# Moving TensorE's operands ahead of later weight copies around three norms, and loading x, norm weights and masks sooner, in a two-block layer on eight cores

## The chip, the cores and the metric

The kernel runs on the eight NeuronCores of one Trainium2 chip, each working alone on its own 128 of the 1024 tokens. The metric is the device time of the slowest core in microseconds. The engines are named as in the profile: PE (TensorE; PEld is its weight load), DVE (VectorE), ACT (ScalarE), POOL (GpSimd), and SP, which issues the weight loads.

## What is computed

Two layers in a row on one sequence, all in float32. Of the reference, cut to the parts that matter here:

```python
# first block
h = rmsnorm(x, norm1_w); proj = h @ w_in
o_a = gated_delta_rule(qa, ka, va, g, beta)          # linear attention, 4 heads
o_b = dilated_attention(qb, kb, vb)                  # softmax attention, 8 heads
x = x + concat([o_a, o_b]) @ w_out                   # unit o1
h = rmsnorm(x, norm2_w)                              # first norm here
u = causal_dwconv(h @ w_up, ffn_conv_w)              # units gu, 3 taps
x = x + (silu(gate) * up) @ w_down                   # unit d1
x = rmsnorm(x, final_norm_w)
# second block
proj = rms_norm(x, norm1_g) @ w_in                   # second norm; units sig, val, vv, uu
mix = concat([spatial_gating(...), conformer_conv(...)])   # a 31-tap convolution
x = x + mix @ w_out                                  # unit o2
f = square(relu(rms_norm(x, norm2_g) @ w_ff1))       # third norm; units f1
x = rms_norm(x + f @ w_ff2, final_g)                 # unit f2
```

## The kernel before

**The weight stream.** All weights come as 206 chunks of 512 KB (`raw`). SP loads a chunk; ACT copies it to a rounded high part (`whi`, tile wh, L1024); DVE subtracts to get the low part (`wlo`, tile wl, L1289); PE multiplies high by high, low by high and high by low (`mm`). wh and wl hold four chunks, so `whi` of chunk n waits for the product of chunk n-4. Up to chunk 43 raw has two slots, from chunk 44 on eight. The units: chunks 36 to 43 are K and V of attention (unit V ends with 43), 44 to 51 o1, 52 to 95 gu (eleven units of four), 96 to 117 d1, 118 to 133 sig, val, vv, uu, 134 to 141 o2, 142 to 173 f1 (eight of four), 174 to 205 f2.

**The halo.** Besides its 128 tokens a core computes 32 earlier ones (the halo) up to the second block's convolution. Their products (`hm`) take the raw chunk straight, two chunks to a stage. A load into a slot waits for `wlo` and, where there is one, for `hm` of the chunk that lay there.

**Orders.** Each engine runs its stages in an order that a planner (`Plan`) fixes before the program is written. It keeps a time per stage and a list of needs (`self.needs`), takes for each engine the ready stage with the longest way to the end, and writes five lists. The waits in the program are written by hand beside it; a stage that is late holds up everything behind it on its engine.

**Attention.** `V` (L1101) are four evictions of V by ACT; `sc` (L2028, L2023) scores by PE; `max` (L1533) adds the mask on DVE; `exp` (L1165), `norm`, `tr`, `pt`, `pv`, `ahi_` and `alo_` (L1549) follow. `masks` is the load of the masks from POOL's queue. `ol 7` (L1523) is the last stage of the linear attention, `alo_ 3` that of the softmax attention.

**A norm.** With number r (2, 4, 5): `res` (L1558, L1562) adds the product to x, which lies in xt; `hx` (L1318) multiplies by the norm's weight, which lies in wide (one of five, two slots); `tn` (L1819) transposes on PE; `hhi` (L1056) and `hlo` (L1337) split the result; parts 0 and 1 are the core's own tokens, part 2 the halo. The factor of the norm (`sq`, `var`, `root`, `rt`) is applied only to the product's result. `xown` loads x, `wide n` the n-th norm weight, `zeroz` (L925) clears a margin, `sguload` loads the gating weights, `w34` (L945) multiplies two norm weights: all of them are on POOL.

**The gate/up stage.** For unit g: `um`, `uh` (L1192, L1194, ACT) evict; `ut` (L1832, L1834, PE) transposes; `tap1` (L1201, ACT), `tap3` (L1570, DVE), `silu_g` (L1207, ACT), `glu` (L1003, L1004, POOL), `ahi` (L1212, ACT), `alo` (L1009, POOL). `ut g` waits for `tap3 g-1`, `tap1 g` for `alo g-2`, since two units share the buffers. POOL's list mixes them with 74 `diag` (L951), each of which builds a 128x128 diagonal of a tap for the second block's convolution, which PE does as products.

**f1.** `relu g` (L1222) evicts; two banks alternate, so unit g+2 begins only when `relu g` is done. `relu 0` waits for `root 5` and `rt 5`.

Of the kernel before, what the change touches and what calls it, by code (L numbers as in the profile page):

```python
# [24 lines left out]
P = 128  # L25
D = 1024
# [4 lines left out]
HALO = 32  # L31
# [61 lines left out]
LAST = {}  # L93
# [142 lines left out]
class Plan:  # L236


    def __init__(self):
        self.needs, self.engine, self.busy, self.rank, self.family = {}, {}, {}, {}, {}  # L240
        self.phase_one()
        self.delta_rule()
        self.attention()
        self.dense()
        self.place()

    def put(self, engine, busy, *stage, after=()):
# [201 lines left out]
    def attention(self):  # L449
        put = self.put  # L450
        last = self.done(("V", 0))
        put("pool", 3.0, "masks", 0, after=[last])
        for t in ATT_ORDER:
# [50 lines left out]
    def dense(self):  # L504
# [3 lines left out]
        put("pool", 2.0, "zeroz", 0, after=free)  # L508
        put("pool", 2.0, "xown", 0, after=free)
        for i in range(5):  # L510
            put("pool", 1.0, "wide", i, after=free if i < 2 else [("hx", i, 1 if i == 3 else 2)])
        put("pool", 3.0, "sguload", 0, after=[("alo_", 3), ("ol", 7)])
# [175 lines left out]
def program(nc, a_in, out):  # L688
    plan = Plan()
    ctx = ExitStack()  # L690
    with ctx:
        def sb(name, shape, dt=F32, where=ctx):
            return where.enter_context(nc.sbuf_tensor(name, shape, dt))
# [63 lines left out]
        ctx2 = ctx  # L757
        xt = [sb("xt_own", [P, D]), sb("xt_halo", [HALO, D])]
        wide = sb("wide", [P, 2, D])
        HOh, HOl = sb("HOh", [P, KT, OWN], F32R), sb("HOl", [P, KT, OWN], F32R)  # L760
        HOf = sb("HOf", [P, KT, HALO])
        acth, actl, actf = sb("acth", [P, FF2, OWN], F32R), sb("actl", [P, FF2, OWN], F32R), sb("actf", [P, FF1, HALO])
        sgt, sgbias = sb("sgt", [P, GH, P]), sb("sgbias", [P, GH, P])
        twice = sb("twice", [P, HALO])
        diag = sb("diag", [P, len(PE_TAPS), P])
        junk = [sb("junk_own", [P, D]), sb("junk_halo", [HALO, D])]
# [125 lines left out]
        def _(pool):  # L892
# [16 lines left out]
            for stage in plan.order["pool"]:  # L909
# [11 lines left out]
                elif name in ("zeroz", "xown", "sguload"):  # L921
                    pool.wait_ge(*at("alo_", 3))
                    pool.wait_ge(*at("ol", 7))
# [9 lines left out]
                elif name == "wide":  # L933
                    if a < 2:
                        pool.wait_ge(*at("alo_", 3))
                        pool.wait_ge(*at("ol", 7))
                    else:
                        pool.wait_ge(*at("hx", a, 1 if a == 3 else 2))
# [56 lines left out]
                elif name == "masks":  # L995
                    pool.wait_ge(*at("mm", LAST["V", 0], 3))
                    for m in range(2):
# [1172 lines left out]
```

## Time and profile before

| | us |
|---|---|
| median of three runs | 805.5 (800.26 to 810.59) |
| the profiled execution | 802.11 |
| its span, slowest core (core 1) | 800.3 |
| spans of the eight cores | 793.0 to 800.3 |
| PE busy | 708.7 (89%) |
| DVE busy | 530.4 (66%) |
| ACT busy | 440.5 (55%) |
| POOL busy | 176.3 (22%) |

The span runs from the first to the last instruction of core 1; 1.8 us of the execution's time lie outside it. PE's busy time is modelled from pipelined products, so that 89% is the share in which products were under way, not in which the array ran at its best; the granted clock (PEclk, 1.00 for 2.4 GHz, 0.50 for 1.2 GHz) says at which of its two levels.

### The profile page before, as it was taken

To read this page: it belongs to the slowest core of one execution; us is meant where nothing else is said; L and a number is where in the kernel's file an instruction comes from. 1 tells how busy PE (TensorE), PEld (TensorE's weight loads), DVE (VectorE), ACT (ScalarE), POOL (GpSimd) and SP (SyncE) were. 2 spreads that over 40 slices of the span, in tenths; PEclk is the share of its full clock that TensorE was granted. 3 is DMA by queue.
4 is the path that set the end of the run, shared out by engine and by line. 5 is a ranking of instruction groups with operands and counts; after the bars stand their busy time and mean duration, and the time that the engine had idled before them with its cause. 6 is when DMAs were issued, how large, how long until landed. Compare 5 with 4: busy or idle time off the path is not lost.

```text
span 800.3 us, 13595 instructions; the slowest of 8 cores (793.0 to 800.3 us)
## 1 busy us (share of the span) xinstructions
PE 708.7 (89%) x5230; PEld 572.4 (72%) x5230; DVE 530.4 (66%) x944; ACT 440.5 (55%) x674; POOL 176.3 (22%) x239
## 2 busy tenths in 40 slices
PE   0899799999999999899797795899997997798996
PEld 0688668889998889778365564677766895677784
DVE  4647975877774434331664766679867776798886
ACT  6547824746433334321565564667755638677774
POOL 6700046006200001000001599964300000000000
PEclk9989989999999999999999898989997998899998
DMA  8442043323462115346213493567567753799893
GB/s 252 138 139 74 27 138 105 85 90 85 114 141 81 34 48 140 96 127 191 79 55 120 137 303 131 187 209 232 191 222 246 233 185 117 238 302 324 287 319 131
DMA packets 35967, 127.08 MB, mean 159 GB/s; under 512 B 4304, under 2 KB 4960, under 8 KB 35648
## 3 DMA queue, kind: packets, MB, share of 16 engines
q1 hardware_dynamic: 32112, 113.21, 44.0%
q0 software_dynamic: 3792, 13.01, 6.6%
q8 instruction: 42, 0.69, 0.3%
q14 instruction: 21, 0.17, 0.1%
HBM read 121.99 MB, written 4.21 MB: 158 GB/s over the span
## 4 chain that ended last, share of the span: by engine, by line
PE 70%; issue 9%; DVE 8%; POOL 5%; ACT 4%; DMA 4%; SPq 0%; POOLq 0%; ACTq 0%; DVEq 0%
PE PS L1711 12%; PE PS L1702 11%; PE PS L1771 7%; PE PS L1773 6%; PE PS L1772 6%; PE PS L1763 6%; PE PS L1659 4%; POOL diag L951 3%; PE PS L1730 2%; PE PS L1857 2%; DVE wl L1289 2%; DMA raw<-in_w 2%; DVE hl L1334 2%; ACT wh L1024 1%; DMA wide<-in_wide 1%
## 5 line engine op out<-in xcount | busy, mean ns | idle before, releaser
L1289 DVE TENSOR_TENSOR wl<-raw,wh 128x1024 fp32r<-128x1024 f32 x206 | 258.4, 1272 | 83.8 <-ACT wh L1024 81.3
L1024 ACT ACTIVATE wh<-raw 128x1024 fp32r<-128x1024 f32 x206 | 215.7, 1057 | 142.9 <-PE PS L1773 47.6
L1771 PE MATMUL PS<-hh,wh 128*128 128x512 f32 (+2 forms) x288 | 110.4, 383 | 6.0 <-DVE hl L1334 3.3
L1773 PE MATMUL PS<-hh,wl 128*128 128x512 f32 (+2 forms) x288 | 105.4, 366 | 0.0
L1772 PE MATMUL PS<-hl,wh 128*128 128x512 f32 (+2 forms) x288 | 105.3, 366 | 0.0
L1711 PE MATMUL PS<-wh,HOh 128*128 128x512 f32 x184 | 78.7, 428 | 8.7 <-DVE HOl L1337 4.7
L1711 PE MATMUL PS<-wh,HOl 128*128 128x512 f32 x184 | 76.1, 414 | 0.0
L1711 PE MATMUL PS<-wl,HOh 128*128 128x512 f32 x184 | 75.9, 412 | 0.0
L1771 PEld LDWEIGHTS PS<-hh,wh 128*128 128x128 f32 x288 | 56.9, 198 | 15.5 <-DVE hl L1334 3.7
L951 POOL TENSOR_SCALAR diag<-ident,par 128x128 f32<-128x128 f32 x74 | 64.1, 883 | 0.0
L1773 PEld LDWEIGHTS PS<-hh,wl 128*128 128x128 f32 x288 | 56.5, 196 | 9.1
L1772 PEld LDWEIGHTS PS<-hl,wh 128*128 128x128 f32 x288 | 56.9, 197 | 7.3
L1711 PEld LDWEIGHTS PS<-wh,HOh 128*128 128x128 f32 x184 | 37.1, 202 | 19.9 <-DVE wl L1289 7.8
L1711 PEld LDWEIGHTS PS<-wl,HOh 128*128 128x128 f32 x184 | 36.9, 200 | 8.9
L1711 PEld LDWEIGHTS PS<-wh,HOl 128*128 128x128 f32 x184 | 37.2, 202 | 7.8
L1570 DVE SCALAR_TENSOR_TENSOR glu<-PS,par,glu 128x158 f32<-128x158 f32 x88 | 28.5, 375 | 20.9 <-ACT glu L1201 20.1
L1763 PE MATMUL PS<-wh,hh 128*128 128x256 f32 x128 | 36.5, 285 | 0.9 <-DVE X L1365 0.9
L1702 PE MATMUL PS<-wh,acth 128*128 128x512 f32 x108 | 35.1, 406 | 2.2 <-DVE wl L1289 1.5
L1763 PE MATMUL PS<-wl,hh 128*128 128x256 f32 x128 | 36.0, 281 | 0.0
L1763 PE MATMUL PS<-wh,hl 128*128 128x256 f32 x128 | 36.0, 281 | 0.0
L1702 PE MATMUL PS<-wl,acth 128*128 128x512 f32 x108 | 33.9, 395 | 0.0
L1702 PE MATMUL PS<-wh,actl 128*128 128x512 f32 x108 | 33.8, 394 | 0.0
(342 smaller groups left out, 1298.6 us busy)
## 6 DMA issues: line engine op xcount, KB each, us to landing
raw<-in_w SPq DMA_DIRECT2D x206, 512.0 KB, 5.6
wide<-in_wide POOLq DMA_DIRECT2D x5, 512.0 KB, 5.2
X<-in_x SPq DMA_DIRECT2D x8, 256.0 KB, 6.9
X<-in_x SPq DMA_DIRECT2D x2, 1024.0 KB, 13.3
sqw<-in_x POOLq DMA_DIRECT2D x8, 256.0 KB, 4.3
l_s<-LT POOLq DMA_DIRECT2D x2, 1024.0 KB, 6.1
TT<-t_s POOLq DMA_DIRECT2D x8, 256.0 KB, 6.2
t_s<-TT POOLq DMA_DIRECT2D x2, 520.0 KB, 9.6
```

The lines of the kernel that those rows point to most:

```text
L951: nc.gpsimd.tensor_scalar(diag[:, a], ident[:], column(C_C31 + 4 * tap + q), None, ALU.mult).then_inc(s["diag"], 1)
L1024: A(wh[:, c % 4], raw(c), ACT.Copy).then_inc(s["whi"], 1)
L1289: TTo(wl[:, c % 4], raw(c), wh[:, c % 4].bitcast(F32), ALU.subtract).then_inc(s["wlo"], 1)
L1334: STT(hl[:, k], X[r][:, k], column(C_N1 + k), hh[:, k].bitcast(F32), ALU.mult, ALU.subtract).then_inc(s["hlo"], 1)
L1570: last = STT(g, PS[:, 5 + side, t * NQ + 2 - back:(t + 1) * NQ - back], column(w + (2 - back) * 2 * FF1), g, ALU.mult, ALU.add)
L1659: last = mm(heads(bank)[:, h], left[:, h], right[:, h], start=True, stop=True)
L1702: last = mm(PS[:, BANK[u][half], :], h[:, m], w[:, n % 4, half * HALF:(half + 1) * HALF], start=m == 0 and i == 0, stop=m == ROWS[u[0]] - ...
L1711: last = mm(PS[:, BANK[u][0], :], h[:, k], w[:, n % 4, cols], start=k == 0 and i == 0, stop=k == KT - 1 and i == 2)
L1763: last = mm(PS[:, BANK[u][t], cols], h[:, kk, tok], w[:, c % 4, wcut], start=k == 0 and m == 0, stop=kk == KT - 1 and m == 2, skip_group_c ...
L1771: mm(dst, wh[:, c % 4, cut], hh[:, k, cols], start=k == 0, stop=False)
L1772: mm(dst, wh[:, c % 4, cut], hl[:, k, cols], start=False, stop=False)
L1773: last = mm(dst, wl[:, c % 4, cut], hh[:, k, cols], start=False, stop=k == KT - 1)
```

## The change

The planner gets extra needs that only set the order (`order_only`); no wait in the program comes from them. For both V units, the fourth `whi` behind the unit's last chunk (so `whi 47` for the second) goes behind the last V eviction. Around the norms the first two `wlo` that follow (54 and 55, 120 and 121, 144 and 145) go behind `hlo` 0 and 1; at the first and third norm `sq` goes behind `hhi` 1; at the first, `res` of the halo goes behind `hlo 0`. xt and wide move in SBUF to where the linear attention's buffers lay, so that `xown`, `wide 0` and `wide 1` wait for `ol 7` alone and no longer for `alo_ 3`. `masks` waits for chunk 41's product, no longer for chunk 43's.

```diff
+        self.order_only()
         self.place()
+
+    def order_only(self):
+        def later(stage, *first):
+            self.needs[stage] += first
+        for a in range(2):
+            later(("whi", LAST["V", a] + 4), ("V", a, 3))
+        for r, w, unit, halo in ((2, 0, "o1", True), (4, 1, "d1", True), (5, 2, "o2", False)):
+            n = LAST[unit,] + 1
+            later(("wlo", n + 2), ("hlo", r, 0))
+            later(("wlo", n + 3), ("hlo", r, 1))
+            if r != 4:
+                later(("sq", r, 0), ("hhi", r, 1))
+            if r == 2:
+                later(("res", w, 2), ("hlo", r, 0))
...
-        put("pool", 3.0, "masks", 0, after=[last])
+        put("pool", 3.0, "masks", 0, after=[("mm", LAST["V", 0] - 2, 3)])
...
-        put("pool", 2.0, "xown", 0, after=free)
+        put("pool", 2.0, "xown", 0, after=[("ol", 7)])
...
-        xt = [sb("xt_own", [P, D]), sb("xt_halo", [HALO, D])]
-        wide = sb("wide", [P, 2, D])
...
+        sb("align", [P, 32])
+        xt = [sb("xt_own", [P, D]), sb("xt_halo", [HALO, D])]
+        wide = sb("wide", [P, 2, D])
...
-                    pool.wait_ge(*at("alo_", 3))
+                    if name != "xown":
+                        pool.wait_ge(*at("alo_", 3))
                     pool.wait_ge(*at("ol", 7))
...
                     if a < 2:
-                        pool.wait_ge(*at("alo_", 3))
                         pool.wait_ge(*at("ol", 7))
...
-                    pool.wait_ge(*at("mm", LAST["V", 0], 3))
+                    pool.wait_ge(*at("mm", LAST["V", 0] - 2, 3))
```

The planner's lists change more than these lines. Three places follow, each as it stands in the program of before and of the change. The lines of the changed program are 17 to 19 higher.

ACT at the start of attention: `X0<-PS` are the V evictions, `wh<-` the high copies (those from raw12 are chunks 46 to 51), `soft` the exponentials. Before:

```order
L1024 ACTIVATE wh<-raw12 128x1024 x2
L1101 ACTIVATE X0<-PS,rst 128x512
L1024 ACTIVATE wh<-raw12 128x1024 x2
L1101 ACTIVATE X0<-PS,rst 128x512
L1024 ACTIVATE wh<-raw12 128x1024 x2
L1101 ACTIVATE X0<-PS,rst 128x512 x2
L1165 ACT_TABLE_LOAD
L1165 ACTIVATE soft,ac<-soft,ac 128x1024 x2
```

and in the change:

```order
L1043 ACTIVATE wh<-raw12 128x1024
L1120 ACTIVATE X0<-PS,rst 128x512 x4
L1043 ACTIVATE wh<-raw12 128x1024 x5
L1184 ACT_TABLE_LOAD
L1184 ACTIVATE soft,ac<-soft,ac 128x1024 x2
```

All four evictions now stand in a row behind chunk 46's high copy, and five high copies stand between them and the first exponential. On PE the first scores moved from behind chunk 47's products to behind chunk 45's.

POOL from the masks to the second `glu`; before:

```order
L998 DMA maskm<-in_mask 128x1024 x2
L927 DMA xt_own<-in_xt 128x1024
L928 DMA xt_halo<-in_xt 32x1024
L941 DMA wide<-in_wide 128x1024
L925 MEMSET actf 128x22x2
...
L941 DMA wide<-in_wide 128x1024 x2
L945 TENSOR_TENSOR wide<-wide 128x1024
L951 TENSOR_SCALAR diag<-ident,par 128x128 x25
L1003 TENSOR_TENSOR actf<-glu 128x2x30
```

and in the change:

```order
L947 DMA xt_own<-in_xt 128x1024
L948 DMA xt_halo<-in_xt 32x1024
L960 DMA wide<-in_wide 128x1024 x2
L1017 DMA maskm<-in_mask 128x1024 x2
L945 MEMSET actf 128x22x2
...
L970 TENSOR_SCALAR diag<-ident,par 128x128 x10
L960 DMA wide<-in_wide 128x1024
L964 TENSOR_TENSOR wide<-wide 128x1024
L970 TENSOR_SCALAR diag<-ident,par 128x128 x24
L1022 TENSOR_TENSOR actf<-glu 128x2x30
```

The loads of x and of two norm weights moved ahead of the masks, ten diagonals ahead of the third norm weight's load, and the first `glu` stands behind 34 diagonals where it stood behind 25. The last diagonal stands ahead of `glu 4` in both; counted, `glu 3` stands behind 68 of them now and behind 62 before.

ACT behind the third norm, from its first split (HOh) to the second unit's eviction (relu2); before:

```order
L1040 ACTIVATE junk_own,small<-xt_own 128x1024
L1056 ACTIVATE HOh<-PS 128x512 x2
L1044 ACT_TABLE_LOAD
L1044 ACTIVATE small<-small 128x1
L1024 ACTIVATE wh<-raw12 128x1024 x2
L1024 ACTIVATE wh<-raw2 128x1024 x2
L1024 ACTIVATE wh<-raw12 128x1024
L1222 ACTIVATE relu2<-PS,small 128x512
L1024 ACTIVATE wh<-raw12 128x1024 x3
L1222 ACTIVATE relu2<-PS,small 128x512
```

and in the change:

```order
L1075 ACTIVATE HOh<-PS 128x512 x2
L1059 ACTIVATE junk_own,small<-xt_own 128x1024
L1043 ACTIVATE wh<-raw12 128x1024 x2
L1043 ACTIVATE wh<-raw2 128x1024 x2
L1043 ACTIVATE wh<-raw12 128x1024 x2
L1063 ACT_TABLE_LOAD
L1063 ACTIVATE small<-small 128x1
L1043 ACTIVATE wh<-raw12 128x1024 x2
L1241 ACTIVATE relu2<-PS,small 128x512 x2
```

The square root with its table load (`root 5`) moved from ahead of six high copies (146 to 151) to behind them, and `relu 0` from behind chunk 150's high copy to behind chunk 153's.

Elsewhere: on DVE at the first norm the list was `wlo 52 53 54`, `res`, `hx`, `res`, halo, `hlo 0`, and is now `wlo 52 53`, `res`, `hx`, `res`, `hx`, `hlo 0`, halo, `hx`, `hlo 1`, `wlo 54 55`; at the second norm `hlo` 0 and 1 moved ahead of `wlo` 120 and 121 and PE's halo stages `hm` 37 and 38 behind chunk 121's products; at the convolution's norm the square root `csd` moved ahead of `whi` 135 to 137 and `mlo` behind `wlo` 137; in d1 `hm` 27 and 28 moved behind chunk 101's products; in attention `wlo 51` moved from ahead of the first `max` to ahead of the fourth.

## Rows read from the trace of the kernel before

**Rows 1.** Waits of PE: line, releaser, us in total, times, longest
```profile
PE PS L1832 <- ACT umt L1192: 9.0, 3, 5.7
...
PE PS L1819 <- DVE hn_own L1318: 8.3, 3, 3.6
...
PE PS L2081 <- DVE cst L1614: 5.1, 1, 5.1
...
PE PS L1711 <- ACT relu L1222: 3.9, 3, 1.4
```

**Rows 2.** Timeline at attention's start: start us, us, engine, operation, xcount [idle before <-releaser]
```profile
367.30 1.06 ACT L1024 ACTIVATE wh<-raw 128x1024 fp32r<-128x1024 f32 x1 [8.21 <-PE PS L1763]
...
385.12 1.25 ACT L1101 ACTIVATE X<-PS,rst 128x512 f32<-128x512 f32 x2
...
391.67 1.15 ACT L1165 ACTIVATE soft<-soft,ac 128x1024 f32<-128x1024 f32 x1 [4.00 <-DVE ac L1540]
...
379.79 1.23 DVE L1289 TENSOR_TENSOR wl<-raw,wh 128x1024 fp32r<-128x1024 f32 x1 [4.48 <-ACT wh L1024]
...
389.94 0.68 DVE L1533 CUSTOM_DVE_ANT_0 soft<-PS,maskm 128x512 f32<-128x512 f32 x1 [3.46 <-issue]
...
386.42 1.98 PE L2028 MATMUL PS<-X,qh 128*64 128x512 f32 x4 [2.36 <-ACT X L1101]
```

**Rows 3.** Timeline of DVE, end of the linear-attention output
```profile
329.35 0.69 DVE L1523 TENSOR_TENSOR mixl<-v,mixh 128x512 fp32r<-128x512 f32 x1 [0.82 <-ACT mixh L1162]
```

**Rows 4.** Timeline of POOL from the masks to the end of the diagonals
```profile
378.90 1.06 POOL L998 DMA_DIRECT2D maskm<-in_mask  x2 [57.95 <-PE PS L1763]
...
446.64 0.53 POOL L941 DMA_DIRECT2D wide<-in_wide  x1 [4.68 <-DVE hn_halo L1318]
...
450.66 2.36 POOL L945 TENSOR_TENSOR wide<-wide 128x1024 f32<-128x1024 f32 x1 [3.48 <-DMA wide<-in_wide]
...
453.01 22.56 POOL L951 TENSOR_SCALAR diag<-ident,par 128x128 f32<-128x128 f32 x25
...
505.33 7.89 POOL L951 TENSOR_SCALAR diag<-ident,par 128x128 f32<-128x128 f32 x7
...
514.18 3.49 POOL L951 TENSOR_SCALAR diag<-ident,par 128x128 f32<-128x128 f32 x6
...
525.30 0.31 POOL L1003 TENSOR_TENSOR actf<-glu 128x60 f32<-128x60 f32 x1
```

**Rows 5.** Timeline of DVE and PE around the first norm
```profile
440.94 0.69 DVE L1318 TENSOR_TENSOR hn_own<-xt_own,wide 128x512 f32<-128x512 f32 x1 [0.39 <-DMA wide<-in_wide]
...
438.29 0.61 PE L1702 MATMUL PS<-wl,mixh 128*128 128x512 f32 x2
...
444.77 0.76 PE L1711 MATMUL PS<-wh,HOh 128*128 128x512 f32 x1 [2.42 <-DVE HOl L1337]
```

**Rows 6.** Timeline of PE in the gate/up stage, two transposes
```profile
519.64 1.06 PE L1832 MATMUL PS<-twice,uht 64*128 64x32 f32 x8 [2.85 <-ACT umt L1192]
...
531.75 0.63 PE L1832 MATMUL PS<-twice,uht 64*128 64x32 f32 x8 [0.54 <-ACT umt L1192]
```

**Rows 7.** Chain that ended last, gate/up stage and d1: start us, us, what
```profile
543.43 5.78 PE PS L1711 x24
...
598.27 5.40 DMA raw<-in_w
```

**Rows 8.** Timeline of PE behind the second norm
```profile
613.00 1.29 PE L1721 MATMUL PS<-raw,HOf 128*32 128x128 f32 x20 [0.57 <-ACT HOf L1058]
```

**Rows 9.** Timeline of ACT at the convolution's norm
```profile
667.27 1.28 ACT L1240 ACT_TABLE_LOAD   x1
```

**Rows 10.** Timeline of PE and ACT behind the third norm
```profile
690.69 0.76 PE L1711 MATMUL PS<-wh,HOh 128*128 128x512 f32 x1 [2.31 <-DVE HOl L1337]
...
701.71 0.67 ACT L1222 ACTIVATE relu<-PS,small 128x512 f32<-128x512 f32 x1
```

**Rows 11.** Windows: start:end length, busy us of PE, PEld, DVE, ACT, POOL, PEclk, DMA, GB/s
```profile
692.00:696.00 4.00, 4.00 (x11) 3.02 (x11) 1.22 (x1) 1.06 (x1) 0.00 (x0) 0.50 0.28 113
```

More of the change, by code:

```diff
@@ L508, in dense @@
         put("pool", 2.0, "zeroz", 0, after=free)
-        put("pool", 2.0, "xown", 0, after=free)
+        put("pool", 2.0, "xown", 0, after=[("ol", 7)])
         for i in range(5):
-            put("pool", 1.0, "wide", i, after=free if i < 2 else [("hx", i, 1 if i == 3 else 2)])
+            put("pool", 1.0, "wide", i, after=[("ol", 7)] if i < 2 else [("hx", i, 1 if i == 3 else 2)])
         put("pool", 3.0, "sguload", 0, after=[("alo_", 3), ("ol", 7)])
```

## The prediction

> **What bounds the kernel now.** I read the page first: PE has products under way for 89% of the span, so what can be won is mostly what PE loses in its waits and at half clock. Then PE's waits [rows 1]: three kinds of them lie where the change works. The transposes of the gate/up stage wait 9.0 us for evictions, 5.7 at the longest. The transposes of the three norms wait 8.3 us for DVE. Transposes at the convolution's norm wait 5.1 us, and f1's products wait 3.9 us, in three waits, for an eviction by ACT. Then I followed each in the timeline.
>
> At attention's start [rows 2] the last V product ends at 378.4 (chunk 47's high copy runs right behind it, its low copy at 379.79), but ACT spreads the four evictions between high copies, the last pair from 385.12 to 386.4. PE's first scores start at 386.42, the first masked maximum at 389.94, the first exponential at 391.67. The masks were asked for at 378.90 [rows 4].
>
> At the first norm [rows 5] o1's last products start at 438.29 and end at 438.9; `hx` starts at 440.94, having waited for the norm weight's load, and gu's first product starts at 444.77, so PE is without products of the stream for 5.9 us.
>
> In the gate/up stage POOL sets the pace [rows 4]: from 453.01 to 525.30 it has no gap, and `glu` and `alo` queue behind diagonals. That hurts PE twice over: it waits for what comes late, and then runs at half clock. The transpose of unit 5 starts at 519.64, that of unit 6 at 531.75 [rows 6], 12.1 us apart, where a unit needs 8.4 (four chunks at 1.4 us, [rows 7]: 24 products, which are four chunks, in 5.78, plus two halo stages and the transpose, some 2.8).
>
> **Part A, attention's start.** The masks' wait moves from chunk 43's products to 41's. `whi 45`, which waits for chunk 41, starts at 367.30 [rows 2], so the masks are asked for 11.4 us earlier and are there. Evictions in a row take 1.25 / 2 each: from 378.7 to 381.2. The scores then start at 381.2, since PE has done chunks 44 and 45 by then. They took 3.5 us before and end by 384.7 at the latest. On ACT `whi` 47, 48, 49 follow until 384.2 (1.0 each); 50 and 51 wait for chunks 46 and 47, which now run behind the scores: PE ends them at about 384.4 and 385.8, ACT 51 at 386.8. With a table load of 1.28 [rows 9] the first exponential starts at 388.1, against 391.67: 3.6 us sooner. `wlo 51` now stands ahead of the fourth `max` and costs that one a low copy, but followed to the third exponential I still find 3.5. The ends: half of it lost behind DVE, -1.8; or the whole way of the maximum, 389.94 to 383.1, kept, -6.8. I take **-3.5**. The softmax chain behind it keeps its order but for `hm 3`, so the 3.5 reach `alo_ 3`.
>
> **Part B, x and norm weights.** They are asked for behind `ol 7`, which ends at 330.0 [rows 3], 100 us sooner, so the first `hx` waits for no load. The loads (three transfers of 512 KB and one of 128 KB) meet the two-slot weight stream there. A chunk lasts 5.6 us on PE in that stretch and is multiplied some three chunks after its copy, so I cost them at nothing; if that cover failed, one late chunk would cost the time of one landing, 5.4 [rows 7], and once. POOL's queue now has the second norm weight wait for the first ahead of the masks: both are long there by 367.3. With the low copy 54 gone, the halo's `res` behind `hlo 0` and no load in the way, the chain behind the last product is `res` 0.7, `hx` 0.7, transpose 0.7, `hhi` 0.6, `hlo` 0.7 and five hand-overs: 3.4 us against 5.9, so -2.5. But this is not yet a term, since POOL decides what PE gets of it.
>
> **Part C, POOL.** Ten diagonals now stand ahead of the third norm weight's load and run from 434.9 to 444 or so (before Part A's shift), while POOL used to be idle. The load then follows `hx` of the halo, at 445.1 for 446.64, and lands 4 us later as before, and `w34` takes 2.36 [rows 4]: the eleventh diagonal starts at 451.5, where the first started at 453.01. `glu 3` stood behind 62 diagonals, three `glu` and three `alo`, and started at 513.2 (505.33 + 7.89, [rows 4]): 60.2 us, of which 53.3 are diagonals, 0.86 each. Now 58 are left: 49.9 + 6.9 = 56.8, so it starts at 508.3, 4.9 sooner. From there unit 5's transpose follows at the same distance. Unit 6's then comes at PE's own rate, 8.4 us later and not 12.1, because POOL is through with the diagonals at 514 and not at 525. That would be 4.9 + 3.7 = 8.6; I take **-7.5**, since four waits of 2 to 4 us of PE remain ahead of it and one may still pull the clock down. The ends: diagonals dearer in their new place, -2; no half clock at all, -11. Behind unit 6 the stage runs at PE's rate in both.
>
> Here a rule of the Trainium skill speaks against the change. First the rows: seven diagonals took 7.89 us (1.13 each) while DVE ran low copies, six took 3.49 (0.58 each) while it ran taps that read PSUM [rows 4]. "SBUF — State Buffer" (Who interferes with whom) says that a DVE instruction with two SBUF inputs contends with a GpSimd instruction that reads SBUF, and the two do not share but exclude each other. By it the ten early diagonals, which meet `wlo`, `hx` and `hlo`, take 11.3 us instead of 9, still ahead of the load at 445.1 or 1 us behind; and the low copies 52 and 53 and `hx`, which PE waits for, would each be held up by up to half a diagonal. The first of the rivals is this mechanism.
>
> **Part D, second norm.** `hlo` goes ahead of `wlo` 120 and 121, and chunk 118's products ahead of the halo stages; before, PE waited 0.57 for the halo's eviction and then did the halo at half clock first [rows 8]. The wait goes and some more of the stage behind, but `whi 126` now stands ahead of the sigmoid and its load is issued some 6 us later: ends -0.5 and -1.6, **-1.0**.
>
> **Part E, convolution's norm.** The square root's table load starts at 667.27 behind three high copies [rows 9]; now it starts at 664.4, so the 5.1 us wait [rows 1] shrinks by about 3. What is late next is `mlo 0`, now behind `wlo 137`: o2's first product at 671.6 for 672.4. Ends +0.7 (more of it at half clock) and -3.0; **-0.5**.
>
> **Part F, third norm.** `hhi` no longer waits for `sq`, nor `hlo` for two low copies: from 690.69 [rows 10] to 689.15, **-1.5**. PE runs at half clock there (0.50 in a full window, [rows 11]); if the shorter pause left it at full clock another 2.9 would go.
>
> **Part G, what the order costs in f1.** `relu 0` used to run at 701.71 [rows 10], well before chunk 149's product. It now stands behind `whi 153`, which waits for that product, and behind `root 5`, whose table load (1.28) now falls between high copies. Unit 2 of f1 needs `relu 0`'s bank. With E the end of chunk 149: `whi 151` ends at E-1.8, table load and root at E-0.3, `whi` 152 and 153 at E+1.65, `relu 0` at E+2.3. So a stall of **+2.3** where there was none; ends 0 and +3.5. The three stalls of this kind that exist, 3.9 us together [rows 1], move to other units and keep their sum.
>
> **The sum.** -3.5 - 7.5 - 1.0 - 0.5 - 1.5 + 2.3 = -11.7 us. The profiled execution took 802.1, so **790.4**. That execution lies 3.4 under the median of the runs; measured against 805.5 the forecast is 1.9% less, against 802.1 1.5%. Some 2% is about what a measurement of this kernel can tell from no change, so this sits just at that line.
>
> **Rivals.** *The diagonals eat their lead.* POOL and DVE exclude each other as above; the ten cost 1.13 or more each and delay `hx` and the third weight's load. For it: the 1.13. Against: POOL was idle there, so only the excess counts. Part C falls to -2.5: 795.4. *PE keeps its clock.* Shorter pauses at the third norm (-2.9 more) and in gate/up (to -10), and attention to -5: -5 - 10 - 1 - 1.5 - 4.4 + 2.3 = -19.6, 782.5. For it: three of the pauses shrink to under 3 us. Against: unit 5's wait of 2.85 [rows 1, 6] was short too, and half clock followed. *Slower: loads set d1's pace.* Halo stages 27 and 28 now run behind chunk 101's products, so a slot comes free only four chunks before it is needed again. Landing 5.4 [rows 7], high copy 1.06 and low copy 1.23 make 7.7 us, four chunks with two halo stages make 7.5: every microsecond of longer landing is paid in each of five groups. If PE, now ahead, presses the loads to 8.4 us, that is 15 us, and 805.4. It outweighs the gain from a landing of 7.7 on. Against: the later groups of d1 had this order before already.
>
> **Chances.** Forecast 0.47, diagonals 0.25, clock 0.22, slower by loads 0.06. The range has to take in the second and third: 780 to 802. Faster by over 2% (under 789.4) is the clock case and the lower third of the forecast's own spread, 0.37; slower by over 2% (over 821.6) would need the load case at twice its price, 0.02; within, 0.61.
>
> **What would show it.** First exponential at 388 and `alo_ 3` 3.5 us sooner; no wait of `hx` for a load; the last diagonal 10 to 14 us sooner on the clock of the trace; transposes 5 and 6 of gate/up 8 to 9 us apart; a new wait of f1's products for relu of about 2.3. It is wrong if the f1 stall takes more than 5, if unit 3's transpose is not 5 us or more ahead of before, or if raw loads show among PE's waits in d1.

## The result and the profile after

The changed kernel takes 795.84 us (median of four runs, 794.14 to 797.85); the kernel before took 807.2 beside it (800.26 to 810.59). The ratio is 0.990, with a 95% interval of 0.9855 to 0.9945: a real gain of about 1%, 8 us in the two profiled executions (794.14 for 802.1; spans 792.4 and 800.3), where 11.7 were forecast. The time lies in the forecast range and on the small side of the sum. Some executions of every kernel are disturbed, with one die at a lower clock, and all comparisons here leave them out.

PE's waits of the changed kernel (line, releaser, us in total, times, longest), to be held against [rows 1]:

```profile
PE PS L1851 <- ACT umt L1211: 12.0, 5, 6.1
PE PS L1838 <- DVE hn_own L1337: 8.7, 4, 4.5
PE PS L1730 <- ACT relu L1241: 5.9, 4, 2.5
```

The wait for the convolution's norm (5.1 us before) has left the top of the list. The relu wait has grown by 2.0. The surprise is the first row: the transposes of the gate/up units wait more than before, 12.0 for 9.0 (12.9 for 8.2 in the median of the eight cores), though the norm ahead of them comes earlier.

Each step can be followed by one instruction that both kernels have. The table gives its start on the trace's clock, as the median of the eight cores, worked out from their timelines ("copy n" is ACT's high copy of chunk n, "unit n" ACT's eviction `umt` of unit n, which PE then transposes). The profile of one core can't stand for this, since the slowest core is core 1 before and core 3 after, and the cores lie up to 8 us apart.

```
                                  before   after   difference
copy 44 (before the change bites)  355.0   354.4    -0.6
first exponential                  388.5   385.7    -2.9
last attention low copy (alo_ 3)   430.3   426.2    -4.1
first norm, first lower half       441.1   435.2    -5.9
first product behind the norm      441.9   436.0    -5.9
first norm, second lower half      450.2   438.7   -11.5
first diagonal on POOL             449.9   428.7   -21.2
unit 0                             455.8   448.9    -6.9
unit 1                             467.6   457.9    -9.8
unit 2                             475.5   472.8    -2.7
unit 3                             493.4   485.9    -7.5
unit 6                             527.8   518.5    -9.3
unit 10                            560.1   552.5    -7.6
copy 119 (end of d1)               600.8   593.5    -7.3
copy 122                           615.8   605.1   -10.7
copy 128                           625.1   621.2    -3.9
copy 138 (convolution's norm)      672.1   663.4    -8.7
copy 142                           677.7   669.6    -8.1
copy 150 (behind the third norm)   697.1   685.3   -11.8
copy 158                           708.3   700.4    -7.8
copy 205 (last)                    783.9   775.4    -8.5
```

The table can't be read closer than one or two us: at copy 44 the kernels of this document lie from 2.0 us ahead of the kernel before to 0.9 behind it, and one that has the same orders and loads as before up to there lies 0.6 ahead. A row can also move because its instruction has another place in its list: the second lower half of the first norm stood behind low copies 54 and 55 and is now ahead of them, so its 11.5 is more than the norm gained, which was 1.8 (from 4.1 to 5.9).

Two kinds of stretch alternate. At and just behind each norm the lead grows, to 9.8, 10.7 and 11.8 us; then it falls back, to 2.7, 3.9 and 7.8. The largest fall is between units 1 and 2. POOL's timeline there, of the changed kernel (start us, us, engine, operation, xcount, [idle before <-releaser]), answers to [rows 4]:

```profile
365.41 1.04 POOL L1017 DMA_DIRECT2D maskm<-in_mask  x2 [30.04 <-PE PS L1782]
...
431.14 8.06 POOL L970 TENSOR_SCALAR diag<-ident,par 128x128 f32<-128x128 f32 x10
441.47 0.60 POOL L960 DMA_DIRECT2D wide<-in_wide  x1 [2.27 <-DVE hn_halo L1337]
445.73 3.03 POOL L964 TENSOR_TENSOR wide<-wide 128x1024 f32<-128x1024 f32 x1 [3.66 <-DMA wide<-in_wide]
448.74 21.55 POOL L970 TENSOR_SCALAR diag<-ident,par 128x128 f32<-128x128 f32 x24
470.27 0.30 POOL L1022 TENSOR_TENSOR actf<-glu 128x60 f32<-128x60 f32 x1
470.54 0.72 POOL L1023 TENSOR_TENSOR glu<-glu 128x256 f32<-128x256 f32 x1
471.24 4.07 POOL L970 TENSOR_SCALAR diag<-ident,par 128x128 f32<-128x128 f32 x7
```

The ten diagonals run early, as forecast. But the gate product of unit 0 (`glu`, 0.72 us of work) starts at 470.54, behind 24 more of them in a row, of 0.90 us each. ACT's timeline shows who stands behind it:

```profile
463.14 0.46 ACT L1213 ACTIVATE uht<-PS,small 128x256 f32<-128x256 f32 x1
471.28 0.42 ACT L1231 ACTIVATE acth<-glu 128x256 fp32r<-128x256 f32 x1 [7.68 <-POOL glu L1023]
471.61 1.23 ACT L1220 ACTIVATE glu<-PS,par 128x158 f32<-128x158 f32 x4
472.71 1.07 ACT L1043 ACTIVATE wh<-raw 128x1024 fp32r<-128x1024 f32 x1
...
475.03 0.67 ACT L1211 ACTIVATE umt<-PS,small 128x512 f32<-128x512 f32 x1
```

ACT takes its instructions in order. From 463.60 to 471.28 it waits for that product, and everything queued behind waits too: the SiLU evictions of unit 1, two weight copies, and the eviction `umt` for which PE's transpose waits. PE's timeline shows that wait, and the windows (start:end, length, busy us and count of PE, PEld, DVE, ACT and POOL, granted clock, DMA share, GB/s) what came with it:

```profile
475.75 0.64 PE L1851 MATMUL PS<-twice,uht 64*128 64x32 f32 x4 [6.07 <-ACT umt L1211]
...
488.82 0.64 PE L1851 MATMUL PS<-twice,uht 64*128 64x32 f32 x8 [1.83 <-ACT umt L1211]
...
512.20 0.64 PE L1851 MATMUL PS<-twice,uht 64*128 64x32 f32 x8 [1.58 <-ACT umt L1211]
521.22 0.64 PE L1851 MATMUL PS<-twice,uht 64*128 64x32 f32 x8 [0.17 <-ACT umt L1211]
```

```profile
446.00:458.00 12.00, 11.61 (x102) 8.07 (x95) 10.50 (x17) 7.92 (x13) 12.00 (x10) 1.00 0.82 241
458.00:474.00 16.00, 11.68 (x82) 8.42 (x80) 7.34 (x13) 8.29 (x15) 16.00 (x23) 1.00 0.82 281
474.00:478.00 4.00, 2.25 (x16) 1.85 (x20) 3.96 (x6) 3.59 (x5) 4.00 (x5) 0.50 0.01 2
478.00:480.00 2.00, 2.00 (x24) 0.86 (x20) 2.00 (x2) 0.00 (x0) 2.00 (x2) 0.50 0.00 0
480.00:512.00 32.00, 26.40 (x176) 17.90 (x168) 19.64 (x34) 18.20 (x34) 31.88 (x43) 0.93 0.58 197
```

PE is idle for 6.07 us, up to 475.75, and from 474 to 480 the granted clock is half (0.50, that is 1.2 GHz). From 480 to 512, DVE and ACT are busy for about 60% of the time and PE for 26.4 of 32 us, while POOL has next to no gap (31.88). Of the four engines POOL alone is short of time here.

### The profile page after: what moved, and what is told of

It reads as the page before. It is cut to its first block, busy times and chain, and to the rows that moved or that the text cites. A ratio compares the mean times of both kernels' runs of the same rounds, so it can differ in the third digit from the quotient of the medians.

```text
span 792.4 us, 13593 instructions; the slowest of 8 cores (784.4 to 792.4 us)
## 1 busy us (share of the span) xinstructions
PE 701.8 (89%) x5230; PEld 562.8 (71%) x5230; DVE 532.1 (67%) x944; ACT 440.6 (56%) x674; POOL 175.5 (22%) x239
## 4 chain that ended last, share of the span: by engine, by line
PE 67%; DVE 9%; issue 9%; ACT 6%; POOL 6%; DMA 4%; SPq 0%; POOLq 0%; ACTq 0%; DVEq 0%
PE PS L1721 11%; PE PS L1730 10%; PE PS L1790 7%; PE PS L1791 6%; PE PS L1792 6%; PE PS L1782 5%; PE PS L1678 4%; POOL diag L970 3%; DMA raw<-in_w 3%; PE PS L1749 2%; PE PS L1876 2%; DVE hl L1353 2%; DVE wl L1308 2%; ACT wh L1043 2%; POOL KV L935 1%
## 5 line engine op out<-in xcount | busy, mean ns | idle before, releaser
L1790 PE MATMUL PS<-hh,wh 128*128 128x512 f32 (+2 forms) x288 | 108.6, 377 | 5.5 <-DVE hl L1353 3.3
L1792 PE MATMUL PS<-hh,wl 128*128 128x512 f32 (+2 forms) x288 | 103.7, 360 | 0.0
L1730 PE MATMUL PS<-wh,HOh 128*128 128x512 f32 x184 | 76.7, 417 | 9.3 <-ACT relu L1241 5.9
L1730 PE MATMUL PS<-wl,HOh 128*128 128x512 f32 x184 | 74.3, 404 | 0.0
L1730 PE MATMUL PS<-wh,HOl 128*128 128x512 f32 x184 | 74.0, 402 | 0.0
L1589 DVE SCALAR_TENSOR_TENSOR glu<-PS,par,glu 128x158 f32<-128x158 f32 x88 | 28.5, 376 | 20.4 <-ACT glu L1220 19.6
```

Source lines behind the costliest of these rows:

```text
L1589: last = STT(g, PS[:, 5 + side, t * NQ + 2 - back:(t + 1) * NQ - back], column(w + (2 - back) * 2 * FF1), g, ALU.mult, ALU.add)
L1730: last = mm(PS[:, BANK[u][0], :], h[:, k], w[:, n % 4, cols], start=k == 0 and i == 0, stop=k == KT - 1 and i == 2)
L1790: mm(dst, wh[:, c % 4, cut], hh[:, k, cols], start=k == 0, stop=False)
L1792: last = mm(dst, wl[:, c % 4, cut], hh[:, k, cols], start=False, stop=k == KT - 1)
```

## The experiments

Eleven kernels ran. The first three ask where the gain went, the others take the answer apart.

### Loads alone, orders alone

The first kernel is the changed one without its call of `order_only`; the second is the kernel before with that call and nothing else.

> The change's loads alone: x, the first norm's weights and the masks are asked for as in the changed kernel, and every row that says which instruction goes ahead of which is as before. The prediction's terms say: the attention's gain (3.5) and the orders round the two later norms (D, E, F) are gone, so 7 to 9 of the 11.7 us are missing if the moved loads carry the first norm's part, and the kernel stands 2 to 4 us below the one before. Theory 1 (POOL's order gives leads back: here the first unit's gate product on POOL stands behind 38 diagonals, more than the 34 of the changed kernel): the first norm is early but the gate and up units give nearly all of it back, ratio to before 0.995 to 1.00. Theory 2 (what masks and x win reaches the end whatever stands on POOL): ratio 0.985 to 0.99, 8 to 12 us.

> The change's orders alone: the loads of x, norm weights and masks stand as in the kernel before. The attention's start, the second norm and the third norm have their new order, the first norm's inputs come late as before. Theory 1: the attention's 3.8 us and the third norm's remain and nothing more, 5 to 7 us below the kernel before (ratio 0.991 to 0.994), and the diagonals are no earlier than before. Rival: the attention's gain is lost again in the first norm, where the late inputs set the pace, so that 1 to 3 us are left (0.996 to 0.999).

Loads alone: ratio to before 0.9966 (0.9926 to 1.0006). In the median core the lead is 2.8 us at unit 1, though POOL's first diagonal is 19.6 us early, and 0.1 us behind at unit 2: theory 1. At copy 205 it is 2.5 us, of which 1.1 was already there at copy 44, ahead of the attention.

Orders alone: 0.9950 (0.9911 to 0.9989), at copy 205 5.9 us ahead in the median core, of which 2.0 at copy 44; the time itself lies between the two expectations, the trace on that of theory 1 if those 2.0 are counted and between them if not. What neither theory had: the second lower half of the first norm comes 12.2 us earlier here, *without* the early loads, since the orders put it ahead of low copies 54 and 55. The first product behind the norm comes 6.7 us earlier, where the last attention low copy was 5.4 ahead: the norm itself gains 1.3 (1.8 in the change, nothing with the loads alone, 2.5 for 2.5). `hx` still waits for the norm weight in this kernel, but for 0.95 us only:

```profile
438.18 0.69 DVE L1335 TENSOR_TENSOR hn_own<-xt_own,wide 128x512 f32<-128x512 f32 x1 [0.95 <-DMA wide<-in_wide]
```

So the change's early loads of x and norm weights are worth 0.5 to 1 us at the norm; the new orders are worth the rest.

### Pacing POOL

This one adds a rule to the changed kernel: from diagonal 20 on, five diagonals wait for each gate product, and the last four for the eleventh unit's.

```diff
+        for i in range(20, len(PE_TAPS)):
+            later(("diag", i), ("glu", (i - 20) // 5))
```

> The changed kernel with the diagonals on POOL held back: from the 20th on, five of them between two gate products, so that unit 0's gate product stands behind 20 diagonals and not 34. Theory 1 (the product behind the diagonals made PE wait 6.1 us for its transpose at 475.75 and the clock fell to half for 474 to 480): PE's waits for transposed gate units fall from 12.0 us to under 4, and the kernel is 5 to 9 us below the changed one, near 787 to 791. Rival 2 (the gate and up units are paced by VectorE's copies and the loads of their weights in any case): the 6.1 us go, others come, and less than 3 us are left at the end, 793 to 796. Rival 3: the last diagonals now come late for the convolution and PE waits there, so that it is no faster or slower.

778.93 us, ratio to before 0.968 (0.9628 to 0.9732), where the changed kernel has 0.990: some 17 us faster than the change, twice what theory 1 had put down. POOL's timeline of the paced kernel, and its windows over the stretch shown above:

```profile
451.45 9.91 POOL L972 TENSOR_SCALAR diag<-ident,par 128x128 f32<-128x128 f32 x10
464.13 0.32 POOL L1024 TENSOR_TENSOR actf<-glu 128x60 f32<-128x60 f32 x1 [2.77 <-ACT glu L1228]
464.40 0.74 POOL L1025 TENSOR_TENSOR glu<-glu 128x256 f32<-128x256 f32 x1
465.12 5.91 POOL L972 TENSOR_SCALAR diag<-ident,par 128x128 f32<-128x128 f32 x5
471.00 0.74 POOL L1030 TENSOR_TENSOR actl<-glu,acth 128x256 fp32r<-128x256 f32 x1
```

```profile
474.00:478.00 4.00, 4.00 (x49) 2.69 (x50) 3.96 (x7) 2.97 (x7) 4.00 (x4) 1.00 0.28 112
478.00:480.00 2.00, 2.00 (x11) 1.61 (x10) 1.75 (x6) 1.44 (x3) 2.00 (x4) 1.00 0.72 197
480.00:512.00 32.00, 32.00 (x260) 22.70 (x258) 29.60 (x42) 26.32 (x46) 32.00 (x31) 1.00 0.68 251
```

POOL now waits for ACT's part of unit 0 and not ACT for POOL. PE is busy for all 32 us of 480 to 512, at full clock; its transposes follow each other 8.8 us apart, at 473.83, 482.62, 491.42, 500.22 and 509.00:

```profile
473.83 0.64 PE L1853 MATMUL PS<-twice,uht 64*128 64x32 f32 x8
482.62 0.63 PE L1853 MATMUL PS<-twice,uht 64*128 64x32 f32 x8
491.42 0.64 PE L1853 MATMUL PS<-twice,uht 64*128 64x32 f32 x8
```

On all eight cores PE's waits for `umt` are gone, and in the gate/up stage so is half clock: it took 13.7 us there (from unit 0's eviction to 580) in the median core of the kernel before, 13.7 in the changed kernel, and at most 0.1 on any core here. Rival 2 falls (DVE is busy for 29.6 of the 32 us, but it keeps up), and so does rival 3: the last diagonal comes 47 us later than in the changed kernel, 554.7 for 507.4, and no wait of the convolution for one appears. The lead is made between units 1 and 6, 8.2 and 25.9 us, and nearly all of it reaches the last copy (24.1).

### Only the first product held

> The changed kernel with one row more: diagonal 20 waits for the gate product of unit 0. The later products keep the planner's places, which then are behind 32, 42, 54 and 67 diagonals (they were behind 51, 58, 71 and 74). Theory 1a (the one long wait for the first transpose costs most, the others are its echo): 5 to 9 us faster than the changed kernel, 787 to 791. Theory 1b (each product that waits behind ten and more diagonals costs its own share: ScalarE waited four times for the product, 22.4 us in all): 9 diagonals of 1.06 us between two products are 9.5 to 12 us of POOL to a unit that PE does in 8.8, so 2 to 3 us a unit stay lost over units 2 to 5, and it lies between, 786 to 790 with waits for transposed units of 3 to 8 us left. Rival: no gain under 3 us.

Four runs of 789.6 to 792.5 us, ratio 0.9826 (0.9748 to 0.9904). Its lead over before is 9.7 us at unit 2, where the changed kernel has 2.7, and 12.3 at copy 205 for 8.5. So this row is worth about 4 us at the end, and spacing the later products the other 12: theory 1b, a little short of its price. It does not price the one long wait by itself, since it moves the later products too: `glu` 1 to 4 stand behind 32, 42, 54 and 67 diagonals, in the changed kernel behind 46, 56, 68 and 74 by its trace (not 51, 58, 71 and 74, as the expectation has it). ACT still waits 22.1 us for gate products in six waits, and PE 6.9 for `umt`.

### The pace without the change

> The kernel before with POOL's diagonals held back as in the paced kernel (from the 20th on, five between two gate products) and nothing of the change. Theory 1, by what the paced kernel showed (units 1 to 5 of the gate and up stage took 33.6 us in place of 51.4): the kernel before has the same fault (47.5 us for the same five units), so it gains 12 to 15 us by the pacing alone, ratio to before 0.981 to 0.986, and the change is worth what it was without it and a little more, about 11 us. Rival: the late first norm and late masks of the kernel before hide most of it, 4 to 8 us (0.990 to 0.995).

Its time, 784.47 us, rests on one execution, so there is no interval; the lead in its trace is 17.9 us at copy 205 in the median core, above both expectations. The fault was in the kernel before all along, and bigger than the change. [Rows 4] showed it: POOL without a gap, gate products behind diagonals. What those rows don't show is who stands behind, and ACT's waits do; this is 450 to 560 us on core 3 of the kernel before (27.6 us in the median core), then on core 3 of the changed kernel, then on core 6 of the paced one:

```profile
ACT acth L1212 <- POOL glu L1004: 30.9, 6, 8.6
```

```profile
ACT acth L1231 <- POOL glu L1023: 24.9, 6, 7.7
```

```profile
ACT acth L1233 <- POOL glu L1025: 4.2, 3, 2.3
```

### The pace with the orders, without the loads

> The kernel before with all rows of the order and the pacing of the diagonals, x, norm weights and masks loaded as late as before: the paced kernel (778.9 us) without the moved loads. Theory (the loads bring nothing that lasts once the diagonals are paced, since the order alone brought the first norm forward by 12 us without them): the same as the paced kernel within 2 us. Rival (the first diagonals, late again, hold the gate product of unit 0 behind 20 of them until POOL gets there, 16 us later than in the paced kernel): PE waits 3 to 10 us at units 1 and 2, and the kernel is 3 to 8 us slower than the paced one.

787.43 us, 0.9818 (0.9789 to 0.9847): the rival. POOL's diagonals start at 449.1 and not 428.9 in the median core, 20 of them run in a row (448.90 to 468.30 on the core shown below), and the transpose of unit 2 waits for what is behind them:

```profile
448.90 19.44 POOL L970 TENSOR_SCALAR diag<-ident,par 128x128 f32<-128x128 f32 x20
```

```profile
473.82 1.07 PE L1851 MATMUL PS<-twice,uht 64*128 64x32 f32 x8 [3.79 <-ACT umt L1211]
```

This gives a table of what the loads are worth (lead over the kernel before at copy 205, median core, us; in brackets the part of it that was gained behind copy 44):

```
                     POOL as planned    POOL paced
nothing else               0            17.9 (17.3)
loads                  2.5 (1.4)        not run
orders                 5.9 (3.9)        16.9 (17.3)
loads and orders       8.5 (7.9)        24.1 (23.5)
```

By the part behind copy 44 the same moved loads, added to the orders, bring 4.0 us where POOL's order is left to the planner and 6.2 where it is paced. For the paced pair the times say it too (0.968 for 0.9818, the intervals lie apart); for the other pair they don't (0.990 for 0.9950, they overlap), so that the loads are worth more with the pace rests on one trace each. The orders bring 3.9 without the pace; with the pace, and late diagonals, nothing (17.3 for 17.3).

### The attention's row alone

> The kernel before with the attention's row alone (the values' copies ahead of the copies of weights 47 and on). Term A by itself: the last of the attention's products is 3.5 to 4 us earlier. What is left of it at the end: 3.5 to 4 us if it passes through (ratio 0.995), 0 to 1 if POOL's diagonals, whose place does not depend on it, set the pace of the gate units and give it back (0.999 to 1.00).

799.58 us, 0.9973 (0.9955 to 0.9992). The lead is 3.2 us at the last attention low copy, 2.5 to 2.9 at units 2 to 6 and 3.1 at copy 205: it passes through. But 1.5 of it was there at copy 44, so this row alone gains 1.7 in the attention and not 3.5 to 4, which fits the 2 us of its time. The loads alone, with the early masks, gain 1.4 there. POOL's first diagonal is 2.0 us earlier too, with the same number of them ahead of each gate product, so the queue gives back little of what moves the whole stage.

### The second norm and the relu

The first kernel leaves out the row for the second norm, `(4, 1, "d1", True)`. The second leaves the third norm's statistic where it stood before and puts `relu 0` behind chunk 150's copy, not behind 153's:

```diff
-            if r != 4:
+            if r == 2:
                 later(("sq", r, 0), ("hhi", r, 1))
+        later(("whi", 150), ("relu", 0))
```

> The changed kernel without the row for the second norm (root and copies of the stage before the gate d1's end): the norm's weights copies and statistics stand there as in the kernel before. Term D of the prediction (minus 1.0): it is 0.5 to 1.5 us slower than the changed kernel. Rival, by the traces (the lead over the kernel before was 9.5 us at the norm's lower half and 3.9 at the copy of weight 128, with that copy now ahead of the sigmoid's own): the row costs 0 to 3 us in the units behind, so that without it the kernel is 1 to 3 us faster. PE's wait for the sigmoid at 624.19 (1.29 us) is then gone.

> The changed kernel without its one new row for the first up unit of the last part: there the third norm's last statistic of VectorE goes ahead of the first relu on ScalarE; here the relu stands right behind the first unit's matmuls as in the kernel before. Theory 1 (term G: the relu held back costs PE some 4 us, seen as the 2.48 us wait at 697.13 and the later ones): PE's waits for the relu fall from 5.9 us to about 3.9, and the end comes 2 to 4 us earlier, 792 to 794. Rival: the wait only moves to the next unit or to the norm's own statistic, 0 to 1 us. Other side: the norm's root comes later and what it feeds is late by up to 2 us.

Without the second norm's row: 0.9912 (0.9850 to 0.9975), not to be told apart from the change's 0.990, so neither expectation is borne out by the time. The kernel is not a clean test either: with the row gone the planner also moves steps in linear attention and at the first norm, and the lead is already 4.7 us smaller at unit 1. Over the stretch of the row itself, copy 119 to copy 138, the lead grows by 0.4 us here and by 1.4 with the row: term D has its sign and about its size there.

Ahead of that stretch the row costs more than it brings. With it the planner writes other lists for the whole gate/up stage, and from unit 6's eviction to copy 119 every kernel that has it is slower (us, median core):

```
without the row: before, attention's row alone, loads alone,
  before with the pace                                         72.7 to 73.2
without it: the change less the row; the paced one with both
  edits (Together, below)                                      73.3, 73.4
with it: the other seven kernels                               74.5 to 76.4
```

Two kernels of these, both paced and with the relu moved, differ in the row alone: 73.4 without it and 75.6 with it. What in the new lists costs the 2 us is not shown. Inside the row's own stretch the lead swings far more, since copy 126 now waits for its weight with the sigmoid behind it (ACT, changed kernel), and PE 1.29 us for the sigmoid:

```profile
620.99 1.06 ACT L1043 ACTIVATE wh<-raw 128x1024 fp32r<-128x1024 f32 x1 [4.95 <-DMA raw<-in_w]
622.06 1.28 ACT L1245 ACT_TABLE_LOAD   x1
623.36 0.69 ACT L1245 ACTIVATE sgm_own<-PS,small 128x512 f32<-128x512 f32 x1
```

With the relu moved: 796.49 us, 0.9893 (0.9839 to 0.9947), no difference that these runs can tell. The trace can. From copy 142 to copy 205 this kernel gains 2.9 us on the kernel before, the changed one 0.4. PE waits for the relu 4.3 us in three, as the kernel before did in 3.9, and no longer 5.9 in four, with 2.48 at 697.13 in the changed kernel:

```profile
697.13 0.47 PE L1730 MATMUL PS<-wh,HOh 128*128 128x512 f32 x1 [2.48 <-ACT relu L1241]
```

```profile
PE PS L1731 <- ACT relu L1242: 4.3, 3, 1.9
```

### Together

> The paced kernel without the second norm's row and with the first relu of the last part put right behind the first unit's matmuls. If the parts add, it is 1.8 us (what the relu's place gave in the median core) and 0 to 3 us (the second norm) below the paced kernel's 778.9: 774 to 777. If the late stages are set by the pace of VectorE's copies, it is the same as the paced kernel, 778 to 780.

> The paced kernel with the first relu of the last part behind the first unit's matmuls, the second norm's row kept. Term G by the traces (the relu's row cost 2.8 to 3.1 us between the third norm and the end in two pairs of kernels): 2.5 to 3.5 us faster than the paced kernel, 775.5 to 776.5 where that had 778.9. If the second norm's row is worth the 1 us of term D, it is also level with or up to 1 us below the kernel that leaves that row out (fast runs near 774); if the row costs, it is 0 to 3 us above it.

The paced kernel with both edits: three runs, 773.25, 774.17 and 774.71 us, ratio 0.9609 (0.9483 to 0.9735). With the relu alone: 778.56 us, 0.9717 (0.9664 to 0.9770). The interval of the plain paced kernel (0.9628 to 0.9732) overlaps both, so by their times no order among the three is shown. From copy 142 on, the kernel with the relu alone gains 2.6 us on the paced kernel and the one with both edits 3.5, as in the pair above; the former was 1.2 us behind at copy 142, so 1.4 are left at copy 205. The two kernels with edits differ in the second norm's row alone, and the one without it leads by 2.2 us more at copy 205 (27.7 for 25.5), about what the row costs behind unit 6. All three beat the change and the kernel before.

## Why the prediction was wrong, step by step

**Part A held.** -3.5 was forecast; the lead grew from 0.6 to 4.1 us between copy 44 and `alo_ 3`. The masks were asked for at 365.41 for 378.90 before. The first exponential came 2.9 us sooner, not 3.6, and the third 5.6.

**Part B was smaller, and not for its reason.** -2.5 was forecast; from `alo_ 3` to the first product behind the norm the lead grew by 1.8, of which the orders give 1.3. Then it grew on, to 6.9 at unit 0 and 9.8 at unit 1. Before, every core ran at half clock for 3.4 to 6.8 us behind this norm; in the changed kernel six of eight cores did not at all. The core shown was at 1.00 from 423 to 474.

**Part C failed, by size.** -7.5 was forecast; from `alo_ 3` to unit 10 the lead grew by 3.5 us (4.1 to 7.6). Its mechanism, that the lead is set by what stands ahead of the products in POOL's queue, held. Three of its terms were sized wrong (medians of the eight cores). First, with part A `glu 3` was to start 8.4 us sooner; it started 6.4 sooner, at 503.8 for 510.2. The diagonals behind `w34` began 3.6 us sooner and not 5.0, as `w34` took 3.24 us where 2.36 was put (3.03 on the core shown), and from there to `glu 3` it took 57.5 us and not 56.8. Second, unit 6 was to gain 3.7 more and gained 2.9: 9.3, where parts A and C together made 11.0. Third, "behind unit 6 the stage runs at PE's rate in both" was wrong: from unit 6 to unit 10 the changed kernel takes 34.0 us for 32.3, which is 1.7 of the missing 4.0. No loads are behind this, since ACT has no wait for a raw weight in these units in any kernel. It goes with the second norm's row, as shown above: in the changed kernel without that row they take 32.5.

The long wait at unit 2 is a miss of its own. "Four waits of 2 to 4 us of PE remain ahead of it" took the first wait for one like the rest. By the new order `glu 0` stands behind 34 diagonals, where it stood behind 25; PE's wait there grew from 3.0 to 6.4 us in the median core, and the lead fell from 9.8 to 2.7. But it is back at 7.5 at unit 3, which is the lead of `glu 1` on POOL (480.4 for 487.9), and 6.4 at unit 5, which is that of `glu 3`. The lead follows the queue, and this wait is not where the 4.0 went.

**Parts D and E held.** -1.5 together; copy 119 to copy 138 gave -1.4. What D left out is what its row does to the lists ahead of it, the 2 us above.

**Parts F and G.** From copy 142 to the first product behind the third norm the lead grew by 1.4 (8.1 to 9.5), where -1.5 stood. It grew on to 11.8 at copy 150; 1.28 us of that is only the table load that moved behind this copy. Of the "2.9 more" if the clock kept up a part came. Before, all eight cores ran at half clock for 6.8 us from this norm on; in the changed kernel four ran so for 3.4 us there, and four for 3.4 us some 14.5 us later, near the relu wait. On the core shown, one of the first four, it is this window, to be held against [rows 11]:

```profile
682.00:686.00 4.00, 4.00 (x12) 3.14 (x11) 3.06 (x4) 1.51 (x3) 0.00 (x0) 0.57 0.43 132
```

Behind copy 150 4.0 us were given back. Two pairs of kernels that differ in the relu's place price G at 2.5 and 2.6 us, a third, in which more differs, at 3.5; +2.3 was forecast. The two parts together: -0.4 for +0.8.

The sum in the median core: -0.6 ahead of the change, -3.5 (A), -3.5 (B and C), +0.3 (d1), -1.4 (D, E), +0.6 up to copy 142, -0.4 (F, G): -8.5. Of the 11.7 forecast the 4.0 in part C are missing and nothing else of weight. Most signs that the prediction named came (the last diagonal 14.0 us sooner, a relu wait of 2.48), and none of those by which it called itself wrong (unit 3's transpose is 7.5 us ahead, where it asked for 5): the main mechanism held, and the size of C did not.

**The rivals.** That the diagonals eat their lead came near in number (795.4), and not by its price: the ten early diagonals took 8.06 us, 0.81 each, where it needed 1.13 or more, and held up nobody. By the Trainium skill ("SBUF — State Buffer", Who interferes with whom) they should have been lengthened by DVE's two-input instructions. They were, but by little: a diagonal that meets none of those takes 0.60, as shown below. Loads setting d1's pace was wrong: no raw load appears among PE's long waits, and d1 kept its lead, 7.6 us at unit 10 and 7.3 at copy 119. PE keeping its clock came true at the first norm on six cores, at the third on four and by half on the others; in gate/up half clock stayed at 13.7 us.

**What I should have seen.** The prediction said of the old kernel that "POOL sets the pace" and that `glu` and `alo` queue behind diagonals. It then priced one product's place in the queue, `glu 3`. It didn't ask which diagonals had to stand ahead of it at all: the convolution needs them more than 100 us later. The old trace pointed at it in one line, ACT's 30.9 us of waits on core 3 for a 0.72 us instruction.

## What to carry to other kernels

When filler work on one engine starts earlier, count again what stands ahead of *each* short instruction that another in-order engine waits for, not of one. Where an engine that "isn't the bottleneck" is without a gap, look at the waits for it on every other engine: the sum there (27.6 us here), not its own busy share (22 to 24% of the span), tells what a better order can win; here it won 17.9. Test a lead with the bound behind it removed: the same loads were worth 4.0 us with POOL's queue in the way, 6.2 without. And when an order is planned anew, compare the stages that were not meant to change: here one row for the second norm cost 2 us in the stage ahead of it.

## What the runs showed of the hardware

POOL's instructions change length with what DVE does beside them. On the eight cores of the changed kernel the 381 diagonals that no low copy and no other instruction of DVE on SBUF alone overlaps take 0.59 to 0.63 us each; the 69 that a low copy (two inputs in SBUF) covers for over 80% take 2.49 us in the median and 2.68 at most. In the paced kernel `glu` on POOL (128x256) takes 0.74 us in some places and 1.71 in others, and in the stretch 450 to 560 us a diagonal takes 1.100 us in the mean, against 0.874 in the changed kernel, where DVE is less busy. Line, engine, operation and shapes, count, busy us, mean ns and idle time before, of the changed kernel and of the paced one:

```profile
L970 POOL TENSOR_SCALAR diag<-ident,par 128x128 f32<-128x128 f32 x64 | 54.9, 874 | 0.0
```

```profile
L972 POOL TENSOR_SCALAR diag<-ident,par 128x128 f32<-128x128 f32 x64 | 69.5, 1100 | 0.0
```

By the Trainium skill ("SBUF — State Buffer", Who interferes with whom) a DVE instruction with two SBUF inputs and a GpSimd one that reads SBUF exclude each other; these rows agree with it. It does not decide anything here: POOL pays 14.6 us more for its diagonals and the kernel is 17 us faster, since hardly any of them is waited for.
